# Routing of the expert blocks: slot weights carried as a ninth slice of the gathered tokens, and evictions and the residual pass on other engines

**Trace summary.** One profiled execution on the slowest core, in us unless ns is written; L12 is line 12 of the kernel. 1 busy time (PEld: TensorE's weight loads), 2 busy tenths in 40 slices (PEclk: granted clock), 3 DMA queues, 4 the chain that ended last, 5 costly groups with the idle time before them and its releaser, 6 DMA issues. The chain is left out here.

```text
span 1681.4 us, 23021 instructions
## 1 busy us (share of the span) xinstructions
PE 1553.7 (92%) x8922; PEld 983.9 (59%) x8922; DVE 851.7 (51%) x1854; ACT 501.4 (30%) x1007; POOL 88.6 (5%) x142
## 2 busy tenths in 40 slices
PE   8999999999799999999979988997899979889997
PEld 4585555554375556555447766775475547646553
DVE  1655544433435554434346645664664346677444
ACT  3230211111225312111135655554121125641211
POOL 0000010100000001100010001000001001000100
PEclk9999999999899989999989999998989989998999
DMA  8977299999761357999995351254449983626794
GB/s 368 374 291 284 91 408 421 421 421 420 314 254 75 149 231 292 420 421 420 421 378 226 136 214 51 101 198 153 156 197 374 420 358 125 251 81 272 315 419 193
DMA packets 62105, 467.22 MB, mean 278 GB/s; under 512 B 7664, under 2 KB 15776, under 8 KB 17184
## 3 DMA queue, kind: packets, MB, share of 16 engines
q1 hardware_dynamic: 61984, 465.59, 68.3%
HBM read 462.81 MB, written 2.76 MB: 277 GB/s over the span
## 5 line engine op out<-in xcount | busy, mean ns | idle before, releaser
L1526 PE MATMUL PS<-ring,catT 128*64 128x256 f32 x3072 | 368.5, 383 | 11.7 <-DMA ring<-in_moe 8.0
L1526 PEld LDWEIGHTS PS<-ring,catT 128*64 128x64 f32 x3072 | 213.3, 137 | 182.0 <-issue 76.9
L782 PE MATMUL PS<-w_split,h_split 128*128 128x512 f32 x1152 | 276.0, 397 | 10.1 <-DVE w_split L867 10.1
L782 PEld LDWEIGHTS PS<-w_split,h_split 128*128 128x128 f32 x1152 | 214.8, 190 | 65.0 <-DVE w_split L867 17.1
L1548 PE MATMUL PS<-ring,hidden_cols 128*64 128x512 f32 x768 | 183.0, 597 | 0.0
L867 DVE TENSOR_TENSOR w_split<-ring,w_split 128x512 fp32r<-128x512 f32 x192 | 131.2, 703 | 76.7 <-ACT w_split L815 76.5
L1798 DVE SCALAR_TENSOR_TENSOR xn_split<-PS,slot_w,xn_split 128x512 fp32r<-128x512 f32 x96 | 72.1, 751 | 191.7 <-ACT xn_split L1647 191.7
L815 ACT CAST w_split<-ring 128x512 fp32r<-128x512 f32 x192 | 118.2, 620 | 114.0 <-PE PS L782 113.4
L1656 ACT ACTIVATE hidden_rows<-PS 128x128 f32<-128x128 f32 x96 | 26.6, 277 | 408.8 <-PE PS L1526 408.8
L1559 PE MATMUL PS<-xn_split,back 64*128 64x512 f32 x768 | 114.3, 415 | 13.5 <-DVE xn_split L1798 13.5
L1647 ACT ACTIVATE xn_split<-PS,slot_w 128x512 fp32r<-128x512 f32 x96 | 66.0, 687 | 156.3 <-PE PS L1548 156.3
(11 more groups left out here) (414 smaller groups left out, 1754.3 us busy)
## 6 DMA issues: line engine op xcount, KB each, us to landing
ring<-in_moe SPq DMA_DIRECT2D x288, 1024.0 KB, 14.7
ring<-in_w_ada SPq DMA_DIRECT2D x16, 3072.0 KB, 14.0
ring<-in_a_w_in SPq DMA_DIRECT2D x23, 2048.0 KB, 9.8
ring<-in_b_w_in SPq DMA_DIRECT2D x8, 2048.0 KB, 18.5
ring<-in_a_w_out SPq DMA_DIRECT2D x2, 3072.0 KB, 11.3
ring<-in_b_w_out SPq DMA_DIRECT2D x2, 3072.0 KB, 10.5
ring<-in_w_mem_kv SPq DMA_DIRECT2D x2, 2048.0 KB, 11.4
ring<-in_a_w_out SPq DMA_DIRECT2D x2, 2048.0 KB, 9.0
```

The lines of the kernel that those rows point to most:

```text
L782: last = nc.tensor.matmul(PS[:, 2 * (i % 2) + t, :], hs[:, hp, k, t * P:(t + 1) * P], wk[:, (KT * i + k) % splits, wp, :], start=k == 0 an ...
L1526: last = nc.tensor.matmul(PS[half * WIN:(half + 1) * WIN, 4 + e % 2, 0:2 * P].rearrange("p (g f) -> p g f", g=2), xf[:, e % 2, k, :], gate ...
```

**Old kernel.**

| | before |
|---|---|
| time, median of 3 runs | 1688.57 us (1683.13 to 1696.36) |
| time of the profiled execution | 1683.13 us |
| span of the profiled execution | 1681.4 us |
| TensorE busy | 1553.7 us, 92% |
| VectorE busy | 851.7 us, 51% |
| ScalarE busy | 501.4 us, 30% |
| GpSimd busy | 88.6 us, 5% |
| mean granted TensorE clock | 0.963 of full speed |

**Computes.**

```python
t = h.reshape(-1, d)
g_prob = jax.nn.softmax((t @ wg_r + bg_r).astype(jnp.float32), axis=-1)
g_idx = jnp.argmax(g_prob, axis=-1)
g_onehot = jax.nn.one_hot(g_idx, N_GROUPS, dtype=jnp.float32)
g_w = jnp.max(g_prob, axis=-1, keepdims=True)
e_logits = (t @ we_r + be_r).astype(jnp.float32).reshape(-1, N_GROUPS, EXPERTS_PER_GROUP_2)
e_sel = jnp.einsum('nge,ng->ne', e_logits, g_onehot)
top_v, top_i = lax.top_k(e_sel, TOP_K_IN_GROUP)
top_w = jax.nn.softmax(top_v, axis=-1) * g_w
in_group = jnp.sum(jax.nn.one_hot(top_i, EXPERTS_PER_GROUP_2, dtype=jnp.float32) * top_w[..., None], axis=1)
gates = (g_onehot[:, :, None] * in_group[:, None, :]).reshape(-1, N_EXPERTS_2)
hid = jax.nn.silu(jnp.einsum('nd,edf->nef', t, w_gate)) * jnp.einsum('nd,edf->nef', t, w_up)
y = jnp.einsum('nef,efd->nd', hid * gates[..., None].astype(hid.dtype), w_down)
```

**Change tried.** For each slot its weight is summed by TensorE from a matrix `weigh` (slots by tokens, the weight where the slot is the token's) and stored as a ninth slice of `xsT`, so that the window copy carries it; an expert's slot weights are then read as the diagonal of a 64-wide window (`lane_diag`). `back` is made from the two halves of the ranks without the 512-wide compare. The rows of weights are no longer broadcast. The residual (low) part of the tokens is made by GpSimd in two passes for each half of the tokens, scale and subtract, instead of one of VectorE. ScalarE evicts all eight slices; VectorE copies the ranks and the ninth slice. Below, bookkeeping of semaphores is left out.

```diff
--- before.py
+++ after.py
@@ -222,6 +222,7 @@
         before = sbuf(ctx, "before", [P, P], BF16)
         ones_b = sbuf(ctx, "ones_b", [P, P], BF16)
         zero = sbuf(ctx, "zero", [P, BANK], BF16)
+        lane_diag = sbuf(ctx, "lane_diag", [P, WIN])
 
         r_loaded = sig("router_loaded")
         x_normed = catT[:].rearrange("p k t -> p (k t)")[:, 0:TT * D].rearrange("p (t d) -> p t d", t=TT)
@@ -1298,12 +1299,12 @@
             XB = (0, 1, 2, 3, 6, 7)
             wr, br = router_weights(m)
             with ExitStack() as st:
-                xsT = sbuf(st, "xsT", [P, KT, S2 + WIN])
+                xsT = sbuf(st, "xsT", [P, KT + 1, S2 + WIN])
                 spare = catT[:].rearrange("p k t -> p (k t)")
-                weights = spare[:, 0:S2]
-                ranks = spare[:, S2:2 * S2]
-                slot_of = spare[:, 2 * S2:2 * S2 + E]
-                xf = spare[:, 2 * S2 + 32:2 * S2 + 32 + 2 * KT * WIN].rearrange("p (b k s) -> p b k s", b=2, k=KT)
+                weigh = spare[:, 0:2 * S2].rearrange("p (t s) -> p t s", t=TT)
+                ranks = spare[:, 2 * S2:3 * S2].rearrange("p (j t) -> p j t", j=2)
+                slot_of = spare[:, 3 * S2:3 * S2 + E]
+                xf = spare[:, 3 * S2 + 32:3 * S2 + 32 + 2 * (KT + 1) * WIN].rearrange("p (b k s) -> p b k s", b=2, k=KT + 1)
 
                 xn_split = sbuf(st, "xn_split", [P, 2, TT, D], F32R)
                 gather = sbuf(st, "gather", [P, TT, S2], F32R)
@@ -1322,8 +1323,8 @@
                 table = sbuf(st, "table", [P, 36], I32)
                 hr = sbuf(st, "hidden_rows", [P, 2, 2, P])
                 hs = sbuf(st, "hidden_cols", [P, 2, 2, WIN])
-                picked = sbuf(st, "picked", [P, S2])
-                weighed = sbuf(st, "weighed", [P, S2])
+                diag_out = sbuf(st, "diag_out", [P, WIN])
+                picked = sbuf(st, "picked", [P, T])
                 back = sbuf(st, "back", [P, 2, T], F32R)
                 slot_w = sbuf(st, "slot_w", [P, 2, 1])
                 rs = stat[:, 3, 0:TT]
...
@@ -1390,6 +1391,12 @@
 
                 @block.gpsimd
                 def _(pool):
+                    pool.wait_ge(*rs_ready.at(1))
+                    for t in range(TT):
+                        plink(nc.gpsimd.tensor_scalar(flat[:, 0:D], x[:, t, :], rs[:, t:t + 1], None, ALU.mult))
+                        pool.wait_ge(*xn_high.at(t + 1))
+                        nc.gpsimd.tensor_tensor(xn_split[:, 1, t], flat[:, 0:D], xn_split[:, 0, t].bitcast(F32), ALU.subtract).then_inc(xn_low.sem, 1)
+                        pool.wait_ge(*xn_low.at(t + 1))
                     nc.gpsimd.memset(xsT[:, :, S2:S2 + WIN], 0.0).then_inc(tail_zeroed.sem, 1)
                     pool.wait_ge(*table_ready.at(1))
                     with nc.gpsimd.If(fits(nc.gpsimd) > 0):
@@ -1397,10 +1404,11 @@
                             start = window_of(nc.gpsimd, e)
                             if e == 0:
                                 pool.wait_ge(*tail_zeroed.at(1))
-                                pool.wait_ge(*xs_taken_act.at(KT // 2))
-                                pool.wait_ge(*xs_taken_dve.at(KT // 2))
+                                pool.wait_ge(*slot_weight_taken.at(1))
+                                pool.wait_ge(*xs_taken.at(KT))
                             if e >= 2:
                                 pool.wait_ge(*z_ready.at(e - 1))
+                                pool.wait_ge(*slot_w_ready.at(e - 1))
                             nc.gpsimd.tensor_copy(xf[:, e % 2], xsT[:, :, bass.ds(start, WIN)]).then_inc(win_ready.sem, 1)
                         for j in range(4):
                             nc.gpsimd.sem_inc(cb_loaded[j].sem, 16 * (E // 4))
@@ -1470,18 +1478,16 @@
                             last = nc.tensor.matmul(PS[:, 4, j * T + t * P:j * T + (t + 1) * P],
                                                     sc[:, 10 + j, t:t + 1].to_broadcast([P, P]), ident[:], start=True, stop=True)
                     last.then_inc(rank_rows.sem, 1)
-                    pe.wait_ge(*xs_taken_act.at(1))
+                    pe.wait_ge(*xs_taken.at(1))
                     for t in range(TT):
                         gathered(6, t)
-                    pe.wait_ge(*xs_taken_dve.at(1))
+                    pe.wait_ge(*weigh_ready.at(1))
+                    for t in range(TT):
+                        last = nc.tensor.matmul(PS[:, 5, :], ones_f[:, 0:1].to_broadcast([P, P]), weigh[:, t, :], start=t == 0, stop=t == TT - 1)
+                    last.then_inc(slot_weight.sem, 1)
+                    pe.wait_ge(*xs_taken.at(2))
                     for t in range(TT):
                         gathered(7, t)
-                    pe.wait_ge(*weight_made.at(1))
-                    for j, w in enumerate((3, 6)):
-                        for t in range(TT):
-                            last = nc.tensor.matmul(PS[:, 5, j * T + t * P:j * T + (t + 1) * P],
-                                                    sc[:, w, t:t + 1].to_broadcast([P, P]), ident[:], start=True, stop=True)
-                    last.then_inc(weight_rows.sem, 1)
 
                     def gate_up_all(e):
 
@@ -1515,10 +1521,6 @@
                         pe.wait_ge(*stream.landed(piece(e, half_of_k)))
                         if half_of_k == 0:
                             pe.wait_ge(*win_ready.at(e + 1))
-                            if e == 0:
-                                pe.wait_ge(*rank_rows_taken.at(1))
-                            if e == 1:
-                                pe.wait_ge(*weight_rows_taken.at(1))
                             if e >= 2:
                                 pe.wait_ge(*turn_taken.at(e - 1))
                         for k in range(4 * half_of_k, 4 * half_of_k + 4):
@@ -1563,6 +1565,8 @@
 
                     pe.wait_ge(*table_ready.at(1))
                     with nc.tensor.If(fits(nc.tensor) > 0):
+                        pe.wait_ge(*xs_taken.at(KT))
+                        pe.wait_ge(*slot_weight_taken.at(1))
                         gate_up(0, 0)
                         gate_up(0, 1)
                         for e in range(E):
...
@@ -1627,15 +1629,10 @@
                     nc.scalar.activation(w1[:, :, 0:G], w1[:, :, 0:G], ACT.Exp).then_inc(exp_out.sem, 1)
                     act.wait_ge(*exp_in.at(2))
                     nc.scalar.activation(sc[:, 5, :], sc[:, 4, :], ACT.Exp).then_inc(exp_out.sem, 1)
-                    for k in range(0, KT, 2):
+                    for k in range(KT):
                         act.wait_ge(*xs_ready.at(k + 1))
                         nc.scalar.activation(xsT[:, k, 0:S2], PS[:, XB[k % 6], :], ACT.Identity, scale=gain[:, k:k + 1],
-                                             bias=shift[:, k:k + 1] if shift is not None else 0.0).then_inc(xs_taken_act.sem, 1)
-                        if k == 4:
-                            act.wait_ge(*rank_rows.at(1))
-                            nc.scalar.copy(ranks, PS[:, 4, :]).then_inc(rank_rows_taken.sem, 1)
-                    act.wait_ge(*weight_rows.at(1))
-                    nc.scalar.copy(weights, PS[:, 5, :]).then_inc(weight_rows_taken.sem, 1)
+                                             bias=shift[:, k:k + 1] if shift is not None else 0.0).then_inc(xs_taken.sem, 1)
                     act.wait_ge(*table_ready.at(1))
                     with nc.scalar.If(fits(nc.scalar) > 0):
                         def high(e):
@@ -1708,10 +1705,6 @@
                         dlink(nc.vector.tensor_tensor(bias_row[:], br[:, 0:C], PS[:, 5, 0:C], ALU.add))
                     brow = br[:, 0:C] if shift is None else bias_row[:]
                     dve.wait_ge(*rs_ready.at(1))
-                    for t in range(TT):
-                        dve.wait_ge(*xn_high.at(t + 1))
-                        nc.vector.scalar_tensor_tensor(xn_split[:, 1, t], x[:, t, :], rs[:, t:t + 1], xn_split[:, 0, t].bitcast(F32),
-                                                       ALU.mult, ALU.subtract).then_inc(xn_low.sem, 1)
                     dve.wait_ge(r_loaded.sem, 32 * (m + 1))
                     dve.wait_ge(*r_ready.at(1))
                     for t in range(TT):
@@ -1758,18 +1751,19 @@
                     dlink(nc.vector.tensor_scalar(sc[:, 6, :], sc[:, 5, :], 1.0, None, ALU.add))
                     dlink(nc.vector.tensor_tensor(sc[:, 6, :], sc[:, 6, :], sc[:, 3, :], ALU.mult))
                     dlink(nc.vector.reciprocal(sc[:, 3, :], sc[:, 6, :]))
-                    nc.vector.tensor_tensor(sc[:, 6, :], sc[:, 3, :], sc[:, 5, :], ALU.mult).then_inc(weight_made.sem, 1)
-                    for k in range(1, KT, 2):
-                        dve.wait_ge(*xs_ready.at(k + 1))
-                        if shift is None:
-                            nc.vector.tensor_scalar(xsT[:, k, 0:S2], PS[:, XB[k % 6], :], gain[:, k:k + 1], None, ALU.mult).then_inc(xs_taken_dve.sem, 1)
-                        else:
```

(37 more changed lines are left out.)

**Outcome.** Change in run time: +1.1%.

The changed kernel takes 1706.56 us (median of 5, 1701.11 to 1709.84) against 1688.38 us for the kernel before (median of 5): a ratio of 1.0107, 95% interval 1.0069 to 1.0144. It is slower by about 18 us, where some 5 us were forecast (1694 us), and outside the stated range. The profiled execution has a span of 1700.2 us at the same mean granted clock (0.963).

A forecast was written before the change was run, and what follows sets the result against it. TensorE was taken to bound the expert loops, so the routing ahead of them counted: 1688.6 + 7.6 (weight products and window copies) - 2.4 (earlier routing) = 1694 us, range 1685 to 1704.

The forecast's parts named there:

- the weight products: Routing ahead of each expert loop: four f32 passes, 1.8 us, now on the path before the last gather product; +7.6 us with window copies.
- moving it to GpSimd starts routing about 1.2 us earlier: Residual pass off VectorE: routing starts earlier in the first block, the second taken to be like it; -2.4 us in all.
- eight evictions: Before each expert loop: ScalarE taking all eight evictions keeps up, since the last waits for TensorE anyway; no cost.
- The shorter VectorE work in the expert loops: Expert loops of the four blocks: TensorE is the limit, so less VectorE work per expert is worth about nothing.
- The strongest way to slower that was named: GpSimd's four passes at 6 us each end late for the gather products: some 9 us a block, about 1730 us.

**Why the prediction was wrong.**

The main cause of the measured loss: the residual pass, moved to GpSimd, runs while VectorE works through its chain of tiny routing instructions, and GpSimd's two-input subtract holds up a two-input VectorE instruction until it ends. In the first block an 8-column instruction of 0.17 us took 2.09 us, and ended 0.02 us after GpSimd's subtract; a 64-column one of 0.23 us took 2.36 us. With nothing but the residual pass put back on VectorE, the changed kernel went from 1706.56 to 1694.77 us; with that move alone on the kernel before, 1688.60 became 1696.88 us. The second cause, smaller and forecast, is the weight products, four TensorE passes ahead of the last gather product: the stretch from the first gather product to the first expert grew by 6.6 us over the four blocks.

- *The step that failed: "moving it to GpSimd starts routing about 1.2 us earlier", a gain of 2.4 us over two blocks.* The start was earlier in the first block as forecast: VectorE's first logits instruction began 5.84 us after TensorE's first transposes of the tokens (188.17 - 182.33) instead of 6.98 (187.58 - 180.60). But VectorE's chain from there to the pick counts (TensorE's matmuls that count the picks of each expert) took 9.89 us instead of 5.23, and the whole stretch from transposes to pick counts went from 12.21 to 15.73 us. Three held instructions make up the 4.66 us: 1.92 and 2.13 us under the two subtracts, 0.61 us under a GpSimd scale. The prediction took the pass off VectorE and left VectorE's other instructions as they were. In the second block, which it took to be like the first, there was no gain to have: in the kernel before, VectorE's pass ended at 616.96 us (614.48 + 2.48), and VectorE then waited 2.21 us for the logits:

```profile
619.16 0.55 DVE L1718 SCALAR_TENSOR_TENSOR rl<-PS,stat,br 128x36 f32<-128x36 f32 x2 [2.21 <-PE PS L1435]
```

  In the last three blocks GpSimd's first subtract had ended before the chain began, so only the second met it, and the stretch grew by 1.4 to 1.5 us in each. Over four blocks this step gave +7.8 us instead of -2.4. In one kernel VectorE made the residuals that are used, and GpSimd made its passes into scratch that nobody reads; the loss was still whole (1707.13 us). So contention does it, not a late result.
- *A wait of TensorE costs again.* In the first block TensorE stood idle for 6.15 us ahead of the pick counts (2.63 before). Windows of the trace (stretch, us; busy time of PE, PEld, DVE, ACT and POOL; granted clock, DMA share, GB/s) show the granted clock behind it, to the first gather product and from there on. The changed kernel, then the kernel before:

```profile
198.20:202.80 4.60, 4.60 (x16) 1.63 (x15) 4.00 (x12) 0.11 (x1) 0.00 (x0) 0.51 0.00 0
202.80:206.00 3.20, 3.20 (x16) 2.65 (x15) 2.82 (x15) 0.00 (x0) 0.00 (x0) 1.00 0.02 5
...
192.90:196.57 3.67, 3.67 (x17) 1.44 (x17) 3.09 (x11) 0.15 (x1) 0.00 (x0) 0.66 0.00 0
196.57:199.80 3.23, 3.23 (x14) 2.61 (x13) 2.88 (x14) 0.00 (x0) 0.00 (x0) 0.85 0.03 5
```

  At 0.51, the lower of its two levels (1.2 GHz), the twelve filler matmuls behind the pick counts took 4.97 us (4.19 before, at 0.66), and the first gather product started at 202.84 though its matrix was ready at 201.68 (200.93 + 0.75). That is the +1.0 us from pick counts to gather in this block. It was not in the sum. About half of it came back: the first 24 gather passes, at 1.00 instead of 0.85 in their first 3.2 us, took 5.80 instead of 6.28 us.
- *The weight products, forecast at +1.9 us a block, +7.6, as four passes that now stand on the path ahead of the last gather product.* The mechanism was right and the size near: from the first gather product to the first expert +1.27, +1.75, +1.77 and +1.79 us, 6.6 in all. The first of these is smaller by the 0.5 us that the faster gather passes gave back. Halving the products took 0.85 to 0.89 us off each block. ScalarE kept up with eight evictions, as forecast; in the last block it waited 1.87 us for TensorE before the last one.
- *The shorter VectorE work in the expert loops, forecast to be worth nothing.* Right: the four loops took 631.6 us before and 632.6 us after, from the first gate/up matmul of each to its last. With the residual pass back on VectorE and a short bf16 product in place of the weight products, what was left of the change gave a ratio of 1.0017 (0.9996 to 1.0038) to the kernel before.
- *The strongest way to slower that was named: GpSimd's four passes, at 6 us each, end so late that the gather products wait for them, 1730 us.* The engine was right and the way was not. The passes took 2.85 and 2.35 us, more than GpSimd's copy rate gives (about 1.27 us) and far less than 6. The four ended at 196.4 us in the first block, and the first gather product started at 202.84, so nothing waited for them.

The Trainium skill, "SBUF — State Buffer", section "SBUF: two separate sides", says that VectorE and GpSimd share one pair of SBUF ports as an exclusive lock: a VectorE instruction in a 2-port perf mode, or with two SBUF inputs where GpSimd reads SBUF, contends with GpSimd's, the one that starts first keeps the pair for its whole length, and the other fully blocks. For the subtracts the trace agrees (the VectorE instructions of 2.09 and 2.36 us started after GpSimd's and ended with it; a one-input reduction ran through in 0.16 us). By that rule the move had a price in the blocks' pick chains, and it could have been asked of the kernel before which two-input VectorE instructions would run beside GpSimd.

**What to carry to other kernels.**

Before work is moved to an idle engine, list what else runs in that stretch on the engines that it may contend with: here GpSimd was 5% busy, but each of its 2.35 us subtracts could hold a 0.2 us instruction of a dependent VectorE chain. A contention of this kind shows on the held engine neither as idle time nor as a wait; compare the length of one small instruction with its length elsewhere, and its end with the end of the other engine's. Two further kernels then tell more: the move alone on the old kernel gives its price (8.3 us here), and the moved work run for nobody tells contention from lateness.

**What the runs showed of the hardware.**

- GpSimd's one-input scale (128x1024 f32 with a scalar for each partition) took 2.85 us, longer than its two-input subtract of the same size (2.35 us), and over twice what its copies make (0.61 us for 512 columns). The Trainium skill, "GPSIMD Engine Reference", section "4.1 Engine selection", calls one-input work roughly line rate and two-input work about 2 times slower than VectorE. The subtract agrees (2.35 us, against 1.24 us for VectorE's scale and subtract in one); the scale does not.
- GpSimd's scale held VectorE for less than its own length. In the first block it spans 191.11 to 193.95; a two-input VectorE instruction was held to 192.24 (0.78 instead of 0.17 us), and the next one, at 192.28, ran in 0.17 us. The Trainium skill, "SBUF — State Buffer", section "SBUF: two separate sides", has the lock held for the whole instruction; by its span in the trace this scale did not hold it that long. Spans on GpSimd are rough, and no kernel here settled which part of it holds the port.
- A one-input VectorE instruction can be held too. In the second block an in-place 8-column TENSOR_SCALAR, 0.17 us in the kernel before, took 0.66 us in the changed kernel and ended at 630.26, with GpSimd's scale (627.39 + 2.84 = 630.23), though the six small ones before it inside that span had their usual lengths. With GpSimd's passes run for nobody it took 1.02 us.
